# A hybrid decoder layer on eight cores: w_down in transfers of 2 MB, the bias table shifted on the chip, nine units of w_up in fp16 halves

### Which function is being tuned?

```python
h = rmsnorm(x, g_mix_pre);  u, q, k, v = split(h @ w_in)          # 1024 -> 4 x 512
y_pool = rmsnorm(pool_mixer(u, w_pool, pool_scale), g_pool_out)   # trailing means of 2, 4, 8, 16
y_attn = rmsnorm(moba_attention(q, k, v, rel_bias), g_attn_out)   # 8 heads of 64
x = x + rmsnorm(concat(y_pool, y_attn) @ w_out, g_mix_post)
ff = square(relu(rmsnorm(x, g_mlp_pre) @ w_up)) @ w_down          # 1024 -> 4096 -> 1024
out = x + rmsnorm(ff, g_mlp_post)
# the score of query i and key j in head h gets rel_bias[bucket(i - j), h], and minus infinity where j > i
```

### What does the change do?

The first twelve units of w_down come as six transfers of two units, with rows of 16 KB in place of 8 KB; a transfer is issued when the one before the last has landed. The rows of DRAM for the bias are gone: sixteen matmuls write each head's row to all partitions of the head, on 32 partitions at a time, and five steps on ScalarE and VectorE shift partition i by i mod 32 elements (by 16, 8, 4, 2 and 1, each kept or moved by a bit of i). Five more units of w_up, nine in all, are split into fp16 halves.

```diff
-EARLY, N_SPLIT = 4, 4
+EARLY, N_SPLIT = 4, 9
...
+SHIFTS = (16, 8, 4, 2, 1)
+SPREAD = NEAR + sum(SHIFTS)
...
+        def down_in(n):
+
+            return w_down_in[n - n % 2 if n < LAST_GROUP else n][-1]
...
+        def shift_views(i):
+
+            n = SPREAD - sum(SHIFTS[:i + 1])
+            source = (shift_a, shift_b)[i % 2]
+            to = bias[:, :, :] if i == len(SHIFTS) - 1 else (shift_b, shift_a)[i % 2][:, :, 0:n]
+            return source[:, :, 0:n], source[:, :, SHIFTS[i]:SHIFTS[i] + n], to
+
+        def spread_bank(p):
+            return bank[4 + p // 2][:, p % 2 * SPAN:p % 2 * SPAN + SPREAD]
...
-            for n in range(N_DOWN):
-                s = DOWN_PLACE[n]
+            def down_place_free(n):
                 if n == 0:
                     sp.wait_ge(mix_pool_mm, 1)
                 elif n == 2:
                     sp.wait_ge(mix_mm, 1)
                 elif n >= 4:
-                    at = UP_PLACE.index(s)
+                    at = UP_PLACE.index(DOWN_PLACE[n])
                     sp.wait_ge(up_used, at + 2 if at < N_SPLIT - 1 else at + 1)
+
+            for n in range(N_DOWN):
+                s = DOWN_PLACE[n]
+                if n < LAST_GROUP and n % 2 == 1:
+                    continue
+                down_place_free(n)
+                if n < LAST_GROUP:
+                    down_place_free(n + 1)
                 if n >= 4:
 
-                    sp.wait_ge(w_down_in[n - 3][-1], 16)
+                    sp.wait_ge(down_in(n - 4 if n < LAST_GROUP else n - 3), 16)
                 source = w_down[0][n * 2 * P:(n + 1) * 2 * P, :]
                 if n < LAST_GROUP:
-                    sp.dma_start(place(s), source.rearrange("(p j) n -> p (j n)", j=2)).then_inc(w_down_in[n][0], 16)
+                    sp.dma_start(weights[:, s:s + 2, :].rearrange("p s n -> p (s n)"),
+                                 w_down[0][n * 2 * P:(n + 2) * 2 * P, :].rearrange("(p j) n -> p (j n)", j=4)).then_inc(
+                        down_in(n), 16)
...
-            pool.wait_ge(diag_copied, 1)
-            pool.dma_start(rows_dram, diag_row).then_inc(rows_out, 16)
+            pool.wait_ge(spread_copied, 1)
             link(nc.gpsimd.memset(q_blocks[:], 0.0))
             pool.sem_inc(consts, 1)
-            pool.wait_ge(rows_out, 16)
-            for h in range(2):
-                pool.dma_start(bias[h * TOK:(h + 1) * TOK, :, :],
-                               bass.AP(rows_dram.tensor, h * SPAN,
-                                       [[1, TOK], [2 * SPAN, NPAIR], [1, NEAR]])).then_inc(bias_in, 16)
-            pool.wait_ge(bias_in, 32)
+            pool.wait_ge(bias_shifted, len(SHIFTS))
...
+            def keep(i):
+                kept, moved, to = shift_views(i)
+                if i == 0:
+                    act.wait_ge(spread_copied, 1)
+                    act.wait_ge(bits_ready, len(SHIFTS) + 1)
+                else:
+                    act.wait_ge(bias_shifted, i)
+                nc.scalar.activation(to, kept, ACT.Copy, scale=no_bit[:, i:i + 1]).then_inc(kept_ready, 1)
...
+                if c == 2:
+                    act.wait_ge(spread_mm, 1)
+                    nc.scalar.activation(shift_a, psum[:, 4:6, :].rearrange("p b (h n) -> p (b h) n", n=SPAN)[:, :, 0:SPREAD],
+                                         ACT.Copy).then_inc(spread_copied, 1)
+            keep(0)
             for m in range(4):
                 up_hi(m)
+                keep(m + 1)
...
-            square(0, x_own[:], prob[:, 0, :], 1 / D ** 0.5)
+            square(0, x_own[:], mix[:], 1 / D ** 0.5)
...
+            for m in range(8, 12):
+                up_hi(m)
             probs_turned(2)
             values(3)
+            for m in range(12, 16):
+                up_hi(m)
...
+            up_hi(16)
+            up_hi(17)
...
+            def shift_left(i):
+                kept, moved, to = shift_views(i)
+                dve.wait_ge(kept_ready, i + 1)
+                nc.vector.scalar_tensor_tensor(out=to, in0=moved, scalar=has_bit[:, i:i + 1], in1=to, op0=ALU.mult,
+                                               op1=ALU.add).then_inc(bias_shifted, 1)
...
+            for i, shift in enumerate(SHIFTS):
+                odd = ident[:, :].rearrange("p (a two w) -> p a two w", two=2, w=shift)[:, :, 1, :]
+                nc.vector.tensor_reduce(has_bit[:, i:i + 1], odd, mybir.AxisListType.XY, ALU.max).then_inc(bits_ready, 1)
+            dve.wait_ge(bits_ready, len(SHIFTS))
+            nc.vector.tensor_scalar(no_bit, has_bit, -1.0, 1.0, ALU.mult, ALU.add).then_inc(bits_ready, 1)
...
-                if c == 1:
-                    dve.wait_ge(diag_mm, 1)
-                    nc.vector.tensor_copy(diag_row, bank[4][0:NHEAD, 0:SPAN]).then_inc(diag_copied, 1)
                 in_lo(c, "v")
             for m in range(4):
+                shift_left(m)
                 up_lo(m)
+            shift_left(4)
...
+            for m in range(8, 11):
+                up_lo(m)
             dve.wait_ge(pT_mm, NPAIR)
             nc.vector.tensor_copy(pT[:, NPAIR - 1, :], score_bank(NPAIR - 1)).then_inc(pT3_ready, 1)
+            up_lo(11)
...
                                     ALU.mult).then_inc(yT_attn, 1)
+            for m in range(12, 16):
+                up_lo(m)
             mean_square(M_ATTN)
+            up_lo(16)
...
                                         ALU.subtract).then_inc(h2_lo, 1)
+            up_lo(17)
...
-            nc.tensor.matmul(bank[4][0:NHEAD, 0:SPAN], rel_tab, onehot, start=True, stop=True).then_inc(diag_mm, 1)
+            for p in range(NPAIR):
+                for q in range(P // QUAD):
+                    head, ahead = 2 * p + q * QUAD // TOK, q * QUAD % TOK
+                    ins = nc.tensor.matmul(spread_bank(p)[q * QUAD:(q + 1) * QUAD, :],
+                                           rel_tab[:, head:head + 1].broadcast_to([BUCKETS + 1, QUAD]),
+                                           onehot[:, ahead:ahead + SPREAD], start=True, stop=True)
+            ins.then_inc(spread_mm, 1)
             keys(1)
             values(0, 1)
             values(1, 1)
-            pe.wait_ge(diag_copied, 1)
+            pe.wait_ge(spread_copied, 1)
...
-                pattern = "p (b q j) -> p b j q" if 4 * g < LAST_GROUP else "p (b j q) -> p b j q"
-                strided = hidden[:, g % 2, :].rearrange(pattern, b=2, j=2)
+                pattern = "p (q j) -> p j q" if 4 * g < LAST_GROUP else "p (j q) -> p j q"
+                strided = hidden[:, g % 2, :].rearrange(pattern, j=4)
                 for b in range(4):
-                    ins = nc.tensor.transpose(bank[g % 2][:, b * P:(b + 1) * P], strided[:, b // 2, b % 2, :], ident[:])
+                    ins = nc.tensor.transpose(bank[g % 2][:, b * P:(b + 1) * P], strided[:, b, :], ident[:])
...
+                    if n < LAST_GROUP:
+                        pe.wait_ge(down_in(n), 16)
```

More of the change, by code:

```diff
@@ L35 @@
 SPAN = 256
+QUAD = 32
+SHIFTS = (16, 8, 4, 2, 1)
+SPREAD = NEAR + sum(SHIFTS)
 WS = 32.0
@@ L102, in hybrid_layer @@
         zeros = sb("zeros", [P, HALF // 2], F16)
-        stat = sb("stat", [P, 80])
+        stat = sb("stat", [P, 96])
         x_flat = x_tok[:, :, :].rearrange("p t n -> p (t n)")
@@ L126, in hybrid_layer @@
         gain_rows = spare[0:G_COLUMNS, 0:P]
-        onehot, diag_row = mgg[0:BUCKETS + 1, 0:SPAN], mgg[0:NHEAD, SPAN:2 * SPAN]
+        onehot = mgg[0:BUCKETS + 1, 0:SPAN]
         rel_tab = q_blocks[0:BUCKETS + 1, 0, 0:NHEAD]
@@ L139, in hybrid_layer @@
         g_ws = stat[:, 70:70 + KC]
+        has_bit, no_bit = stat[:, 80:80 + len(SHIFTS)], stat[:, 88:88 + len(SHIFTS)]
         psum = ctx.enter_context(nc.psum_tensor("psum", [P, 8, HALF], F32))
         bank = [psum[:, i, :] for i in range(8)]
-        rows_dram = nc.dram_tensor("diag_rows_dram", (NHEAD, SPAN), F32, kind="Internal").ap()
+        aT_flat = aT[:, :, :].rearrange("p f t -> p (f t)")
+        shift_a = aT_flat[:, 0:NPAIR * SPREAD].rearrange("p (b n) -> p b n", b=NPAIR)
+        shift_b = aT_flat[:, NPAIR * SPREAD:NPAIR * (2 * SPREAD - SHIFTS[0])].rearrange("p (b n) -> p b n", b=NPAIR)
         x_in = [sem(f"x_in{t}") for t in range(NT)]
@@ L149, in hybrid_layer @@
         w_down_in = [[sem(f"w_down_in{n}_{j}") for j in range(1 if n < N_DOWN - 2 else 2)] for n in range(N_DOWN)]
-        gain_in, post_in, table_in, pool_in, own_copied, rows_out, bias_in, y_stored = (
-            sem(n) for n in ("gain_in", "post_in", "table_in", "pool_in", "own_copied", "rows_out", "bias_in", "y_stored"))
+        gain_in, post_in, table_in, pool_in, own_copied, y_stored = (
+            sem(n) for n in ("gain_in", "post_in", "table_in", "pool_in", "own_copied", "y_stored"))
         consts, pool_step, dve_step = sem("consts"), sem("pool_step"), sem("dve_step")
@@ L158, in hybrid_layer @@
             sem(n) for n in ("in_hi_done", "in_lo_done", "uqk_used", "up_used"))
-        diag_mm, diag_copied, bias_masked = sem("diag_mm"), sem("diag_copied"), sem("bias_masked")
```

(8 more changed lines are left out.)

### What did one profiled run look like?

One profiled execution on the slowest core, in us unless ns is written; L12 is line 12 of the kernel. 1 busy time (PEld: TensorE's weight loads), 2 busy tenths in 40 slices (PEclk: granted clock), 3 DMA queues, 4 the chain that ended last, 5 costly groups with the idle time before them and its releaser, 6 DMA issues.

```text
span 162.6 us, 2182 instructions; the slowest of 8 cores (160.9 to 162.6 us)
## 1 busy us (share of the span) xinstructions
PE 148.4 (91%) x881; PEld 73.1 (45%) x881; DVE 62.7 (39%) x103; ACT 60.4 (37%) x91; POOL 14.3 (9%) x41
## 2 busy tenths in 40 slices
PE   6995969999999999999999989999999999996760
PEld 6993923444444446546653655333334433322110
DVE  4047689997589934894010461000000000000022
ACT  3526599696377665434102121014015620000020
POOL 5511103030005000002001010010000000000000
PEclk9999999999999999999999999999999999999996
DMA  5999999999999999999999999999999999999702
GB/s 187 212 286 325 335 333 343 333 326 271 311 347 337 325 315 343 341 322 337 343 333 341 347 324 331 343 343 320 318 292 306 322 345 316 345 346 299 253 9 65
DMA packets 9090, 49.46 MB, mean 304 GB/s; under 512 B 1023, under 2 KB 1672, under 8 KB 4472
## 3 DMA queue, kind: packets, MB, share of 16 engines
q1 hardware_dynamic: 8840, 48.79, 91.7%
q0 software_dynamic: 160, 0.40, 1.4%
q10 hardware_dynamic: 80, 0.13, 0.2%
HBM read 49.05 MB, written 0.27 MB: 303 GB/s over the span
## 4 chain that ended last, share of the span: by engine, by line
PE 48%; DMA 39%; DVE 5%; ACT 3%; issue 2%; SPq 0%; POOL 0%; POOLq 0%; DVEq 0%; ACTq 0%
DMA weights<-in_w_down_dram 34%; PE psum L783 13%; PE psum L755 11%; DMA hT<-in_w_down_dram 5%; PE psum L773 4%; PE psum L842 4%; PE psum L746 4%; PE psum L739 3%; PE psum L765 2%; PE psum L795 2%; ACT weights L416 2%; DVE weights L575 2%; DVE hT L566 2%; PE psum L815 1%; PE psum L800 1%
## 5 line engine op out<-in xcount | busy, mean ns | idle before, releaser
L977 PE MATMUL psum<-weights,aT 128*64 128x512 f32 x112 | 24.9, 595 | 1.5 <-DMA weights<-in_w_down_dram 1.5
L783 PE MATMUL psum<-weights,hT 128*128 128x512 f16 x96 | 22.3, 379 | 1.8 <-DVE weights L575 1.8
L755 PE MATMUL psum<-hT,weights 128*128 128x512 f16 x96 | 22.0, 379 | 1.7 <-DVE hT L570 1.4
L575 DVE SCALAR_TENSOR_TENSOR weights<-weights,stat 128x512 f16<-128x512 f32 (+2 forms) x17 | 19.9, 1212 | 1.9 <-ACT weights L416 1.7
L719 DVE TENSOR_TENSOR mgg<-psum,rows 128x256 f32<-128x256 f32 x1 | 0.4, 425 | 51.1 <-ACT hidden L445 51.1
L416 ACT ACTIVATE weights<-weights,stat 128x512 f16<-128x512 f32 (+2 forms) x17 | 17.6, 1089 | 6.1 <-DMA weights<-in_w_in_dram 3.3
L977 PEld LDWEIGHTS psum<-weights,aT 128*64 128x64 f32 x112 | 7.8, 137 | 17.6 <-issue 16.0
L755 PEld LDWEIGHTS psum<-hT,weights 128*128 128x128 f16 x96 | 9.2, 98 | 13.2 <-DVE hT L570 1.6
L783 PEld LDWEIGHTS psum<-weights,hT 128*128 128x128 f16 x96 | 9.3, 99 | 12.4 <-issue 2.0
L944 PE MATMUL psum<-weights,aT 128*64 128x512 f32 x64 | 14.5, 595 | 0.0
L746 PE MATMUL psum<-ident 128*128 128x128 f32 x76 | 11.6, 318 | 1.6 <-POOLq L349 1.6
(11 more groups left out here) (141 smaller groups left out, 150.0 us busy)
## 6 DMA issues: line engine op xcount, KB each, us to landing
weights<-in_w_down_dram SPq DMA_DIRECT2D x14, 1024.0 KB, 9.9
weights<-in_w_up_dram SPq DMA_DIRECT2D x12, 1024.0 KB, 22.7
weights<-in_w_in_dram SPq DMA_DIRECT2D x8, 1024.0 KB, 20.0
weights<-in_w_out_dram SPq DMA_DIRECT2D x4, 1024.0 KB, 23.0
x_tok<-in_x_dram SPq DMA_DIRECT2D x4, 512.0 KB, 7.9
hT<-in_w_up_dram SPq DMA_DIRECT2D x2, 1024.0 KB, 19.8
x_tok<-in_w_up_dram SPq DMA_DIRECT2D x2, 1024.0 KB, 20.3
hT<-in_w_down_dram SPq DMA_DIRECT2D x4, 512.0 KB, 7.8
```

Source lines behind the costliest of these rows:

```text
L575: nc.vector.scalar_tensor_tensor(out=in_split(c, part, 1), in0=place(c)[:, in_columns(part)], scalar=g_ws[:, c:c + 1], in1=in_split(c, par ...
L755: ins = nc.tensor.matmul(score_bank(p), w_uqk[:, c, w, 2 * HALF + p * P:2 * HALF + (p + 1) * P], hT[:, :, a, c, :], start=c == 0 and n == ...
L783: ins = nc.tensor.matmul(v_bank(t), hT[:, t, a, c, :], w_v[:, c, w, :], start=c == 0 and n == 0, stop=c == KC - 1 and n == 2)
L977: ins = nc.tensor.matmul(ff_bank[h * TOK:(h + 1) * TOK, :], aT[:, f, :], place(DOWN_PLACE[n])[:, at:at + HALF], start=f == 0, stop=f == NF ...
```

### What were the times without the change?

| what | value |
|---|---|
| time, median of 3 runs | 165.82 us (165.2 to 165.9) |
| the profiled execution: its own time, span | 164.64 us, 162.6 us |
| TensorE busy | 148.4 us (91% of the span) |
| VectorE, ScalarE busy | 62.7 us, 60.4 us |
| GpSimd busy | 14.3 us |
| DMA, mean over the span | 49.46 MB at 304 GB/s |
| clock granted to TensorE, by core | 0.988 to 0.997 |

### What was predicted before the run?

The weights were taken to bound the kernel, with TensorE almost a second limit. 165.8 us less 1.6 (bias through DRAM) less 0.4 (w_down rows) gave 163.8 us, range 162.0 to 166.6 us.

### Did it help?

Run time went up by 1.0%.

The changed kernel is slower: 1.0105 times the kernel before, with a 95% interval of 1.0068 to 1.0143 (about 167 us beside 165.2 us). The forecast was 163.8 us. The ratio depends on the chip: on another one, beside the experiments, it was 1.0237 times the kernel before (1.0185 to 1.0289), about 166 us beside 162.5 us. In many executions a die, or two of its cores, ran at a mean granted clock between 0.82 and 0.93 and took longer; such dies are left out of every number here.

What follows compares the result with a forecast made beforehand.

Steps and rivals of the forecast that it cites:

- The step that failed: w_down's first twelve units, twelve megabytes: rows of 16 KB may help a stream already at 337 GB/s; 0.4 us gained.
- What goes, the bias through DRAM: Bias table no longer travels through DRAM, so the weight stream runs 1.0 to 2.3 us earlier; 1.6 us taken.
- a queue of small packets: The bias table's DRAM queue, put at 1.4% of 162.6 us on the sixteen engines, 2.3 us.
- the slow stretch: From 36 to 40 us, around the bias table's landing: 252 GB/s, not about 335, which lost 1.0 us.
- TensorE's path: New matmuls and waits against time given back: about even, with 2.58 us idle to cover the transfers' 2.0 us.
- sixteen new matmuls that spread the bias: Float32 matmuls of 207 columns on TensorE: 2.8 us with two side by side, 1.4 us with four.
- five more units in halves: w_up units on TensorE: six slots, 1.29 us, replace four float32 matmuls, 1.73 us; 2.2 us back in all.
- The way to the other side: Shifts and splitting delay ScalarE and VectorE over 4 us, spread matmuls run two at a time: 167.3 us; slower, chance 0.17.

### Why was the prediction wrong?

The forecast was 163.8 us, 2 us faster than before; the kernel became about 1% slower, and 2.4% on a second chip. In the numbers below, the slowest core of a die is compared with that of the kernel before on the same chip; by it the change costs 2.9 us on the second chip. The edits were timed in other series, some on a third chip, each beside the kernel before, and a difference has a standard error of 0.25 to 0.45 us.

**The main cause: too few bytes queued behind the waits.** SyncE issues a w_down transfer only when an earlier one has landed whole. Twelve of the sixteen units of 1 MB now come in pairs of 2 MB. Unit 13 waits for the pair 10/11, and just 1 MB (unit 12) is queued behind that wait, where 2 MB were before. The DMA engines ran dry there: their busy share from 140 to 144 us fell from about 1.0 to 0.44 to 0.93 by core, and on the slowest core to 0.05 to 0.11 between 144 and 147 us. Moving this one wait a transfer back left 0.5 us of the loss, so it took 2.4 of the 2.9 us away; it was timed on a third chip, where the change itself did not run and the pairs alone cost 3.0 us. Making the same wait one unit later in the kernel before, with nothing else changed, cost it 1.1% (0.5% to 1.8%), 1.7 us by the slowest core, and made such a hole (0.57 to 0.98 by core). With the pairs and their long rows kept and every wait moved back by one to four units, the whole loss was gone: 0.6 us less than the kernel before, and 2.5 us less than the change if the two are set beside each other directly. That kernel keeps TensorE's wait for a whole pair of 2 MB, so this is not what cost the time.

**How a queue of 1 MB runs dry.** The engines do not finish a transfer together. On the slowest core the DMA share was worth four of the sixteen engines from 143 to 144 us and one after 145 us, while the rest stood idle. Unit 13 was issued at 144.9 us and bytes flowed again only from 147 us, 2.1 us later. An estimate from these numbers: at 330 GB/s 1 MB lasts 3.2 us, so an engine that is more than 1.1 us ahead of the last one runs out of work before new bytes come. The Trainium skill, page "DMA: Bandwidth & Descriptors", section "Why a DMA increments its semaphore by 16 and not by 1", says that a DMA runs on up to sixteen engines that finish independently, and that only the full count means that all data has landed. The trace agrees: the share steps down through 0.26 and 0.11 while the wait lasts, to one engine's part of 0.05 to 0.07 behind it.

**The step that failed** is the one that took w_down's new shape as a gain of 0.4 us: "Rows of 16 KB may help w_down, but its stream already runs at 337 GB/s", it said, and it counted nothing for the waits. It looked at the rate inside the stream (337 GB/s) and not at what the waits between transfers would leave in the queue. The measured term has the other sign. The pairs alone, put into the kernel before, cost 3.0 us; in the changed kernel they cost 3.7 us, taken across two chips (2.9 against -0.8 with units of 1 MB). The Trainium skill, page "Perfetto Trace Analysis", section "DMA Optimizations", says that larger DMAs make better use of the memory's bandwidth, with 2 KB made 4 or 8 KB as its example. Here rows were of 8 KB already, and no run shows a gain from 16 KB. With the waits as in the change, rows of 8 KB in the same 2 MB transfers were 2.7 us faster.

**Long rows need a longer queue.** Rows of 8 KB took 2.7 us away at the waits of the change, as much as the moved wait did, so the one wait is not the whole account. Once that wait was moved, they took 1.6 us. Both edits together took 4.0 us, less than the 5.1 us of the two apart, but that difference is not clear of the scatter. With the one wait moved, and 2 MB behind the wait ahead of it, the share from 136 to 140 us was 0.77 to 0.94 by core with long rows and 0.93 to 0.99 with short ones: with long rows even a queue of 2 MB ran short. The slowest core of the change shows it earlier too, with a share of 0.51 from 112 to 114 us behind a queue of 2 MB. At the same waits the cores of a die ended 4.5 us apart with long rows and 3.1 us with short ones, and the slowest core is what is timed. With every wait moved back, long rows kept, they ended 1.3 us apart, and the kernel was 0.6 us behind the one with short rows and the one moved wait (-0.6 against -1.1 us, standard error 0.3 us). Why long rows use up a queue sooner was not tried and stays open.

**What goes, the bias through DRAM: right in kind, too large in size.** Without the trip through DRAM the weight stream was to run 1.0 to 2.3 us earlier, and 1.6 us was taken. On the same core the rate from 36 to 44 us rose from 287 to 325 GB/s, 0.3 MB or 0.9 us. With w_down in units of 1 MB the rest of the change was worth 0.8 us. The share of the engines' time that a queue of small packets takes (2.3 us) overstated it; the bytes that the slow stretch had lost (1.0 us) came near.

**TensorE's path: about as forecast.** Its sixteen new matmuls that spread the bias were put at 1.4 to 2.8 us and took 1.64 us, near four at a time. w_up's first matmul began 0.9 us later (96.92 for 96.00 us), and w_down's 1.2 us earlier (123.07 for 124.28 us): five more units in halves gave back 2.1 us, as forecast.

**The way to the other side was the wrong one.** The strongest way named to a slower kernel had ScalarE and VectorE hold TensorE back by over 4 us. They became busier by 15 and 17 us, nearly all of it inside their idle time: TensorE started w_up 0.9 us late, less than the spread matmuls alone take. That this way came out at 167.3 us, close to the measured 167 us, is luck.

### What carries over to other kernels?

When loads are merged into larger transfers, count again the bytes that stay queued behind each wait for a landed transfer, above all where the large transfers give way to small ones. They must cover the start of the next transfer and the lead of the fastest engine. Here 1 MB, which lasts 3.2 us at 330 GB/s, did not. Twice that did with rows of 8 KB, and fell short in places with rows of 16 KB. For a time set by the slowest core, look at all cores' DMA shares in the same stretch; the spread of their ends (1.7 us before, 7.2 us after) was the first sign.

### What did the runs show of the hardware?

Rows of 16 KB brought no higher rate than rows of 8 KB where the queue was long enough to leave no hole: from 100 us to the landing of the last byte, the cores moved 319 GB/s in the mean with long rows and every wait moved back, and 321 GB/s with short rows and the one wait moved. A transfer issued into engines that were idle but for one took 2.1 us until its bytes showed (144.9 to 147 us). After 3.2 us without a matmul on the slowest core the granted clock of TensorE fell to 0.50 (1.2 GHz) from 145 to 147 us, and was back at 1.00 (2.4 GHz) by 148 us; four records a microsecond ran in place of six to eight. It did not set the end here: TensorE stood idle again for 1.5 us between 151 and 158 us, and the last matmuls waited for the last weights:

```profile
144.84 6.84 PE L1048 MATMUL psum<-weights,aT 128*64 128x512 f32 x24 [3.16 <-DMA weights<-in_w_down_dram]
...
158.55 1.08 PE L1048 MATMUL psum<-hT,aT 128*64 128x512 f32 x4 [0.17 <-DMA hT<-in_w_down_dram]
```
